# Seven-product gates also in layer 0's items 5 to 7, with all sixteen weight sums spread over other stages

**Trace summary.** One profiled execution on the slowest core, in us unless ns is written; L12 is line 12 of the kernel. 1 busy time (PEld: TensorE's weight loads), 2 busy tenths in 40 slices (PEclk: granted clock), 3 DMA queues, 4 the chain that ended last, 5 costly groups with the idle time before them and its releaser, 6 DMA issues.

```text
span 3373.0 us, 61266 instructions; the slowest of 8 cores (3341.0 to 3373.0 us)
## 1 busy us (share of the span) xinstructions
PE 3258.9 (97%) x17819; PEld 1648.9 (49%) x17819; DVE 2321.9 (69%) x3497; ACT 1728.8 (51%) x3678; POOL 1215.5 (36%) x1496
## 2 busy tenths in 40 slices
PE   5998999999999999999999999999999999999999
PEld 2443444444443444445556654545445454545555
DVE  4674756757575674758575878686867778686866
ACT  4553535545354553546364555463645546364644
POOL 2342323326244362534232334333323334233322
PEclk8999999999999999999999999999999999999999
DMA  9999987759789696988967664647465564747574
GB/s 186 193 186 214 202 212 189 211 174 216 205 201 229 176 206 196 220 218 218 241 193 246 210 210 141 214 144 230 157 201 171 158 209 132 232 147 238 188 236 151
DMA packets 172434, 666.25 MB, mean 198 GB/s; under 512 B 37232, under 2 KB 68624, under 8 KB 126032
## 3 DMA queue, kind: packets, MB, share of 16 engines
q1 hardware_dynamic: 144736, 575.23, 53.8%
q0 software_dynamic: 26336, 87.04, 18.0%
q10 hardware_dynamic: 1040, 0.07, 0.0%
HBM read 676.47 MB, written 97.18 MB: 229 GB/s over the span
## 4 chain that ended last, share of the span: by engine, by line
PE 78%; DMA 10%; DVE 4%; issue 4%; POOL 2%; ACT 2%; SPq 1%; DVEq 0%; ACTq 0%; POOLq 0%
PE psb L846 29%; PE psb L668 17%; PE psb L788 6%; PE psb L813 5%; PE psb L759 4%; PE psb L511 4%; DMA PT<-wun 3%; PE psb L542 3%; DMA wslot<-wun 3%; PE psb L797 2%; PE psb L803 2%; PE psb L738 1%; PE psb L732 1%; DMA wsh<-PT 1%; DMA xmid<-x 1%
## 5 line engine op out<-in xcount | busy, mean ns | idle before, releaser
L846 PE MATMUL psb<-xn,wslot 128*128 128x512 bf16 (+3 forms) x6336 | 1258.1, 360 | 6.6 <-DVE gv L1492 2.7
L846 PEld LDWEIGHTS psb<-xn,wslot 128*128 128x128 bf16 x6336 | 611.5, 97 | 646.7 <-issue 14.2
L1152 ACT ACTIVATE gv<-psb,pv 128x512 f32<-128x512 f32 (+3 forms) x792 | 583.2, 740 | 357.2 <-PE psb L846 356.2
L668 PE MATMUL psb<-actT,wslot 128*128 128x512 bf16 (+3 forms) x3168 | 656.9, 363 | 24.1 <-DVE actT L1497 13.8
L1489 DVE SCALAR_TENSOR_TENSOR gv<-psb,pv,gv 128x511 f32<-128x511 f32 (+3 forms) x792 | 554.6, 700 | 135.9 <-ACT histp L1156 89.7
L1492 DVE SCALAR_TENSOR_TENSOR gv<-psb,pv,gv 128x510 f32<-128x510 f32 (+3 forms) x792 | 556.2, 702 | 84.6 <-DVE gv L1489 2.8
L668 PEld LDWEIGHTS psb<-actT,wslot 128*128 128x128 bf16 x3168 | 302.5, 98 | 370.5 <-issue 79.4
L1750 POOL TENSOR_TENSOR actT<-gv 128x512 bf16<-128x512 f32 (+3 forms) x360 | 424.2, 1178 | 1.1 <-issue 1.1
L1758 POOL TENSOR_TENSOR gv<-gv,corr 128x4 f32<-128x4 f32 x396 | 84.7, 214 | 862.9 <-DVE gv L1492 862.6
L1142 ACT ACTIVATE gv<-gv 128x512 f32<-128x512 f32 (+3 forms) x396 | 235.0, 593 | 125.2 <-POOL gv L1758 124.8
L788 PE MATMUL psb<-xn,wslot 128*128 128x512 bf16 (+3 forms) x1280 | 277.3, 359 | 4.9 <-DMA wslot<-wun 4.9
(11 more groups left out here) (146 smaller groups left out, 3682.7 us busy)
## 6 DMA issues: line engine op xcount, KB each, us to landing
wslot<-wsc SPq DMA_DIRECT2D x287, 1024.0 KB, 7.0
wslot<-wsc SPq DMA_DIRECT2D x129, 704.0 KB, 5.3
wslot<-wsh SPq DMA_DIRECT2D x64, 896.0 KB, 6.4
wslot<-wun POOLq DMA_DIRECT2D x43, 1024.0 KB, 17.1
wsc<-wslot SPq DMA_DIRECT2D x20, 1024.0 KB, 13.5
wsc<-wun POOLq DMA_DIRECT2D x80, 256.0 KB, 10.0
x<-xT SPq DMA_DIRECT2D x48, 256.0 KB, 10.1
xmid<-x SPq DMA_DIRECT2D x48, 256.0 KB, 5.7
```

Source lines behind the costliest of these rows:

```text
L668: ins = e.matmul(out=psb[b][:, 0:N], lhsT=wd[:, k, :], rhs=actT[:, k, 0:N], start=(k == 0), stop=(k == 21))
L846: ins = e.matmul(out=psb[b][:, 0:N], lhsT=wu[:, k, o:o + 128], rhs=xb[:, k, 0:N], start=(k == 0), stop=(k == 7))
L1152: e.activation(out=gv[:, 2 * ub + half, 0:N], in_=psb[b][:, 0:N], func=ACTF.Identity, bias=pvc(l, OFF_CB + c, 1), scale=pvc(l, OFF_CW[2] + ...
```

**Old kernel.**

| what | value |
|---|---|
| median of three runs | 3407.38 us |
| profiled execution, its own time | 3374.67 us |
| its span, slowest core | 3373.0 us |
| cores | 3341.0 to 3373.0 us, mean granted clock 0.989 to 0.992 |
| PE / DVE / ACT / POOL busy | 97% / 69% / 51% / 36% |
| DMA moved | 666.25 MB, mean 198 GB/s |
| load of one f32 gate block (1 MB), issue to landing, median of 8 | 19.4 us |

**Task.**

```python
for l in range(2):                                  # two layers, x is (frames, 1024)
    xn = rms_norm(x, norm_mix)
    proj = xn @ w_in        # q 512 | k 128 | v 128 | pool_in 512 | gates 2 x 1024
    a  = sliding-window attention(q, k, v)          # (T, 512)
    pl = multi-scale pooling mixer(pool_in)         # (T, 512)
    ya, yb = a @ w_br_attn, pl @ w_br_pool          # (T, 1024) each
    g = sigmoid(gates + gate_bias)
    x = x + (g[0] * ya + g[1] * yb) @ w_out
    h = causal_conv3(rms_norm(x, norm_ffn) @ w_up)  # (T, 5632)
    x = x + (gelu(h[:, :2816]) * h[:, 2816:]) @ w_down
```

**Modification.** The seven-product scheme is also used in items 5, 6 and 7. Sixteen weight blocks are summed instead of eight: blocks 0 to 7 (layer 0's) in items 1 to 4, blocks 8 to 15 (layer 1's) in items 5, 6, 7 and 9. In items with plain gates (1 to 4 and 9) one block is loaded at the start of the gate stage and summed at its steps 1 to 3, and the other is loaded ahead of the up-projection and summed at pairs 2 to 7. In items 5 to 7 both are summed in the up-projection, at pairs 2 to 7 and 9 to 14; the second is loaded after unit 4 of the up-projection, as before. In seven-product items the output projection begins four blocks instead of three before it needs the last gate result, and the next item's norm sum stands after the second of them.

```diff
@@ -186,7 +186,7 @@
     xmid = nc.dram_tensor("xmid", [D, NTOK + TS], F32, kind="Internal").ap()
     wsc = nc.dram_tensor("wsc", [2 * NU, 128, UEL], BF16, kind="Internal").ap()
 
-    wsh = nc.dram_tensor("wsh", [8, 128, 3584], BF16, kind="Internal").ap()
+    wsh = nc.dram_tensor("wsh", [16, 128, 3584], BF16, kind="Internal").ap()
 
     es = ExitStack()
     with es:
@@ -306,12 +306,13 @@
 
         def seven_products(g):
 
-            return g["l"] == 1 and not g["lead"]
+            return g["l"] == 1 and not g["lead"] or g["l"] == 0 and g["it"] > 4 and not g["final"]
 
         MIXP = 6
 
 
-        SUMS = {3: (0, 1), 4: (2, 3), 5: (4, 5), 6: (6, 7)}
+
+        SUMS = {1: (0, 1), 2: (2, 3), 3: (4, 5), 4: (6, 7), 5: (8, 9), 6: (10, 11), 7: (12, 13), 9: (14, 15)}
 
 
         STREAM, RELEASE = [], []
@@ -338,11 +339,11 @@
 
         def from_input(un):
             it, u = un
-            return u == "wb" or (items[it]["l"] == 0 and it <= UIDX[u] % 3)
+            return u == "wb" or (items[it]["l"] == 0 and u[0] != "h" and it <= UIDX[u] % 3)
 
         def written_back(un):
             it, u = un
-            return u != "wb" and items[it]["l"] == 0 and it == UIDX[u] % 3
+            return u != "wb" and u[0] != "h" and items[it]["l"] == 0 and it == UIDX[u] % 3
 
         def unit(w, it, u):
 
@@ -817,14 +818,13 @@
             def out_proj(g, n):
                 it = g["it"]
                 bs = []
-                for m in range(2):
+                for m in range(4 if seven_products(g) else 2):
+                    if m == 2 and n:
+                        norm_sum(n["it"], "n1")
                     bs.append(begin(it, "out", m))
                     out_part(g, m, bs[m], 0, 7)
-                if n:
+                if n and not seven_products(g):
                     norm_sum(n["it"], "n1")
-                if seven_products(g):
-                    bs.append(begin(it, "out", 2))
-                    out_part(g, 2, bs[2], 0, 7)
                 for m in range(len(bs)):
                     out_part(g, m, bs[m], 7, 8)
                 if n and n["lead"]:
@@ -1583,9 +1583,10 @@
                 s, n, l = SLOT[(it, u)], usize(u), items[it]["l"]
                 released(w, i)
                 if u[0] == "h":
-                    w.wait_ge(h_out.sem, h_out.at(int(u[1])))
-                    w.wait_ge(h_cast.sem, h_cast.at(int(u[1])))
-                    e.dma_start(out=wslot[s][:, 0:n], in_=wsh[int(u[1])]).then_inc(w_in[s].tick(it, u), 16)
+                    c = 8 * l + int(u[1])
+                    w.wait_ge(h_out.sem, h_out.at(c))
+                    w.wait_ge(h_cast.sem, h_cast.at(c))
+                    e.dma_start(out=wslot[s][:, 0:n], in_=wsh[c]).then_inc(w_in[s].tick(it, u), 16)
                     return
                 if l == 0:
                     first = (UIDX[u] % 3, u)
@@ -1634,6 +1635,9 @@
                     return
                 sq = sqb[n % NSQ][:, 0:N]
                 if m == 1:
+                    for i, c in ((it - 2, 1), (it - 1, 0)):
+                        if ni == "n1" and i in SUMS and (c or not seven_products(items[i])):
+                            w.wait_ge(hsum.sem, hsum.at(SUMS[i][c], 5))
                     e.tensor_tensor(out=acc[:, 0:N], in0=sqb[(n - 1) % NSQ][:, 0:N], in1=sq, op=ALU.add).then_inc(summed.tick(it, ni, m), 1)
                     return
                 w.wait_ge(summed.sem, summed.at(it, ni, m - 1))
@@ -1699,10 +1703,12 @@
                 w.wait_ge(P.full[b], u)
                 e.tensor_copy(out=Vcar[0][:], in_=Vw[:, ti, :]).then_inc(carried.tick(it, "v"), 1)
 
-            def weight_sums(m, i):
+            def weight_sums(m, i, it):
 
                 a11, a12, a21, a22 = sums_in[:, 0:4, 0, :], sums_in[:, 4:8, 0, :], sums_in[:, 0:4, 1, :], sums_in[:, 4:8, 1, :]
                 w.wait_ge(h_in.sem, h_in.at(m))
+                w.wait_ge(summed.sem, summed.at(it, "n2", 7))
+                w.wait_ge(edge_c.sem, edge_c.at(it))
                 if i == 0:
                     e.dma_start(out=wsh[m][:, 0:1024].rearrange("p (k c) -> p k c", k=8), in_=sums_in[:, :, 0, :]).then_inc(h_cast.tick(m, 0), 16)
                     e.dma_start(out=wsh[m][:, 1024:1536].rearrange("p (k c) -> p k c", k=4), in_=a22).then_inc(h_cast.tick(m), 16)
@@ -1728,8 +1734,6 @@
                 w.wait_ge(c_pv.sem, c_pv.at(0))
                 w.wait_ge(edged.sem, edged.at(it - 1, 21))
                 w.wait_ge(summed.sem, summed.at(it, "n2", 7))
-                if it - 1 in SUMS:
-                    w.wait_ge(hsum.sem, hsum.at(SUMS[it - 1][1], 5))
                 if hid == "s":
                     w.wait_ge(c_hist.sem, c_hist.at(1))
                 else:
@@ -1758,8 +1762,10 @@
                     e.tensor_tensor(out=v, in0=v, in1=cv[:, :, j, :], op=ALU.add).then_inc(edged.tick(it, j), 1)
                     if 0 < j < 21:
                         product(j - 1)
-                    if it in SUMS and j % 10 in (2, 3, 4, 5, 6, 7) and j < 20:
-                        weight_sums(SUMS[it][j // 10], j % 10 - 2)
+                    if it in SUMS and 1 < j < 8:
+                        weight_sums(SUMS[it][0 if seven_products(g) else 1], j - 2, it)
+                    if it in SUMS and seven_products(g) and 8 < j < 15:
+                        weight_sums(SUMS[it][1], j - 9, it)
                     if j % 2:
                         f = j // 2
                         casts(g, 1 if f % 2 else 2)
@@ -1793,6 +1799,9 @@
                 for m in range(8):
                     if seven_products(g) and 0 < m <= MIXP:
                         mix(g, m - 1)
+                    if it in SUMS and not seven_products(g) and 0 < m < 4:
+                        weight_sums(SUMS[it][0], 2 * m - 2, it - 1)
+                        weight_sums(SUMS[it][0], 2 * m - 1, it - 1)
                     early = (0, 0, 1, 1, 1, 1, 2, 2)[m]
                     for _ in range(early if seven_products(g) else 0 if m < 3 else 1 if m == 3 else 2):
                         if todo:
@@ -1926,10 +1935,9 @@
 
                 b, u = P.of(it, "ao", len(items[it]["tiles"]) - 1)
                 w.wait_ge(P.full[b], u)
-                if m > 0:
-                    w.wait_ge(hsum.sem, hsum.at(m - 1, 5))
-                    w.wait_ge(h_cast.sem, h_cast.at(m - 1))
-                src = wun[NU + UIDX[f"g{m // 2}"]].rearrange("p (k b a c) -> p k b a c", k=8, b=2, a=2)
+                w.wait_ge(hsum.sem, hsum.at(m - 1, 5))
+                w.wait_ge(h_cast.sem, h_cast.at(m - 1))
+                src = wun[m // 8 * NU + UIDX[f"g{m % 8 // 2}"]].rearrange("p (k b a c) -> p k b a c", k=8, b=2, a=2)
                 e.dma_start(out=sums_in, in_=src[:, :, :, m % 2, :]).then_inc(h_in.tick(m), 16)
 
             def store_sums(m):
@@ -1958,9 +1966,13 @@
                 it, n = g["it"], nxt(g)
                 if n and n["lead"]:
                     load_keys(n)
+                if it in SUMS and not seven_products(g):
+                    load_gate_weights(it, SUMS[it][0])
                 for u in [f"h{m}" for m in range(8)] if seven_products(g) else ["g0", "g1", "g2", "g3"]:
                     after(it, u)
                 after(it, "ya")
+                if it in SUMS and not seven_products(g):
+                    store_sums(SUMS[it][0])
                 if n and n["lead"]:
                     pool_matrix(n)
                 after(it, "out0")
@@ -1971,18 +1983,20 @@
                     if n["lead"]:
                         after(n["it"], "wb")
                     states_out(n)
+                if it in SUMS:
+                    load_gate_weights(it, SUMS[it][0 if seven_products(g) else 1])
                 if it == 2:
                     for l in range(2):
                         e.dma_start(out=vs_o[l, 0:128 - TS, :], in_=cv_d[l, TS:128]).then_inc(st_cp.tick("v", l), 16)
                         e.dma_start(out=kcp_o[l], in_=cktm_d[l, TS:128, :]).then_inc(st_cp.tick("k", l), 16)
-                if it in SUMS:
-                    load_gate_weights(it, SUMS[it][0])
                 for f in range(11):
                     after(it, f"up{f}")
-                    if it in SUMS and f == 4:
+                    if it in SUMS and not seven_products(g) and f == 5:
+                        store_sums(SUMS[it][1])
+                    if it in SUMS and seven_products(g) and f == 4:
                         store_sums(SUMS[it][0])
                         load_gate_weights(it, SUMS[it][1])
-                    elif it in SUMS and f == 9:
+                    if it in SUMS and seven_products(g) and f == 8:
                         store_sums(SUMS[it][1])
                 conv_out(g)
                 far = items[it + 2] if it + 2 < NI else None
```

**Forecast.** PE was taken to set the end (busy 189.5 of 190 us where it has no outside wait). Terms -8.8 - 11.8 + 12 + 4 + 2 = -2.6 us gave a stated 3402 us, range 3370 to 3430.

**Effect.** The edit cost 1.2% of the run time.

The changed kernel took 3438.36 us (median of four runs), the kernel before 3402.24 us on the same chip. The ratio is 1.0117, with a 95% interval from 1.0074 to 1.0161: the change makes the kernel slower by 1.2%, 36 us by these medians and some 40 by the ratio. Some executions of either kernel, in which the cores of one die show a lower granted clock, take longer; the ratios leave those out, and the traces are compared on core 5 and on cores 4 to 7, whose clock after the change was 0.985 where the other die's was 0.970.

What follows compares the result with a forecast made beforehand.

Steps and rivals of the forecast that it cites:

- Seven products save 8.8 us: Gate stages of items 5 to 7: seven products save 3.2 us each in items 5 and 6, about 2.4 in 7.
- The gaps behind items 3 and 4 go, 11.8 us: Down-projections of items 3 and 4: the second block is loaded before the up-projection, so 5.9 us go in each.
- The second block of items 5 to 7, asked for three pairs earlier, makes POOL stand 10 us longer and costs 12 us in all: Up-projections of items 5 to 7: POOL's longer stand costs 3 us an item, plus 3 us for item 7's new sums.
- The gate-stage blocks of items 1 to 4 and 9 cost 4 us, since POOL is idle there: Before the first norm add: landing (19.4 us) and sums (some 8) fill POOL's idle 29.72 us; 4 us includes delayed conversion loads.
- The larger weights beside the conversions, 2 us: Items 5 to 7: the larger seven-product weights, moved beside the weight conversions, may cost 2 us.
- The strongest way to a slower kernel: Gate stages: POOL stands for late blocks, delaying squares and PE by 6 us in each of five items; about 3435 us.

**Why the prediction was wrong.**

The forecast was 3402 us with a range from 3370 to 3430, a hair faster than before (its own terms gave 3404.8); the kernel took 3438.36 us, by the ratio 1.2% more than before. The main cause is that weight blocks are asked for before they have landed, on POOL, whose program is in order, so that the norm adds and products behind them come late and PE stands. With five of the sixteen blocks left out (the gate-stage blocks of items 1 and 2, the second of item 7, both of item 9) the ratio to the kernel before fell from 1.0124 to 1.0018. With all of POOL's work kept and only the loads of four of them, and so the waits, taken away, it was 1.0033. With the gate-stage sums moved behind the norm adds, at the same bytes, item 9's gate stage and output projection went from 43.7 back to 31.1 us, so it is the wait and not the traffic that costs the time there.

- *Seven products save 8.8 us.* The gate stages did shrink as forecast, from 41.4 to 38.3 us in items 5 and 6, and by 2.2 in item 7. With plain gates and everything else unchanged the kernel was 5 us slower than the change by the medians, not 8.8; the intervals of the two ratios overlap, so this size is rough. Item 7 took 165.7 us with plain gates and 166.0 with seven products, so nothing of the gain was left there.
- *The gaps behind items 3 and 4 go, 11.8 us.* Right: these items fell from 201.2 and 201.7 to 195.3 and 195.4 us, 12.2 together.
- *The second block of items 5 to 7, asked for three pairs earlier, makes POOL stand 10 us longer and costs 12 us in all.* POOL did not stand longer. In items 5 and 6 it stood 9.7 to 11.8 us for this block, where it had stood 9.5 to 11.6 before: issued at the same place, the block landed 10 us earlier. These items ended 3.7 and 2.6 us shorter than before, where the terms gave about nothing. Item 7, which had no sums before, grew by 17.0 us, where the terms gave 3.6: the forecast priced it like its neighbours. But its pairs of 384 columns take 2.6 us where theirs take 3.5, and the first load, the sums, the conversion out of the one buffer and the second load are a chain that doesn't shrink with them: the block landed 45 us into a stage that had taken 57.2. Asking three pairs earlier was not the fault in item 7 either: with the sums put back to pairs 12 to 17 item 7 still took 164.4 us. Behind the chain stand POOL's other transfers: with the wait for the second block taken away the item was still at 159.8 us, and on the cores where POOL then waited over 9 us for conversions of weights the up-projection took 70.5 us or more, where it waited 2 us or less 61.0 at most.
- *The gate-stage blocks of items 1 to 4 and 9 cost 4 us, since POOL is idle there.* This is the step that failed most: items 1, 2 and 9 grew by 9.8, 3.8 and 13.4 us, 27 in all. With the loads of their gate-stage blocks left out they gave back 20.3 us of it, so the term of 4 us was too small by about 16. The forecast took POOL's idle 29.72 us from item 4, a gate stage of 41 us, and a median landing time of 19.4 us from issue. It didn't ask when SP would issue the load, nor how long each item's gate stage is. In item 1 the transfer took 10 us, but SP issued it 37 us into the stage, having waited 29.5 us for a store; the trace of the kernel before has this wait too, 31.5 us. In item 9 it landed 17 us into a gate stage that had taken 22 us, and the sums stood until 26 us. In items 3 and 4 the same block fitted as forecast, and cost nothing. The other 6.7 us of the 27 stand in item 9: 3 in its gate stage, where POOL still makes the sums, and 4 in its up-projection, where the second block is summed, for which the forecast had no term in items 1, 2 and 9.
- *The larger weights beside the conversions, 2 us.* No run shows a cost of their own; items 5 and 6 came out shorter than before.
- *The strongest way to a slower kernel* named this mechanism and 3435 us, but spread as 6 us over each of five items and left outside the range. It came in three of the five, with item 7 beside them. So the mechanism was seen and priced too low in the forecast itself, and that 3435 us came so near is luck: 17 of the 44 us of the longer items came from item 7, in whose gate stage no block is summed.

What stays open: in items 1 and 7 no run takes the wait away and keeps the bytes, so what traffic adds there is argued from the traces. In item 1 with the sums behind the norm adds PE waited 16.3 us for weights, 14.6 before the change; in item 7 PE waited for no weights. Why the second block lands sooner when POOL asks for it sooner is open too.

**What to carry to other kernels.**

Work that is hung into an idle stretch of an in-order engine must be priced at its worst item, not at a typical one. Take the time when its input is issued, which another engine's queue decides, and compare it with the shortest stage and with the first operation that stands behind it. Where two blocks share one buffer, the second's place is set by the chain of load, use, copy out and load again, and moving its use by a few steps doesn't help. Putting the sums behind what the critical engine waits for frees that stretch, but check what the later release of the buffer starts: here it gave back only 6 to 8 us of the kernel's time.

**What the runs showed of the hardware.**

- A 1 MB load of a weight block landed 10.3 us after its issue in item 1, with a DMA share of 0.91 over the item, and 17.3 us after it in item 7 with the second block's sums at pairs 12 to 17; the median before the change was 19.4 us. In item 1 its lateness was a late issue.
- The time from issue to landing was no constant of the transfer. In items 5 and 6, issued at the same place, the second block landed 23 to 24 us after issue before the change, when POOL asked for it at pair 12, and 13 to 15 us after issue with the change, when POOL asked at pair 9; POOL stood about 10 us for it both times.
- Fewer waits of one kind uncovered another: with the second block's load gone, POOL waited 9.5 us in item 7 on core 0 for the weight conversions that it starts itself, where it had waited for none of them with the load in place.
- The granted clock was lower behind a gap of PE: with the change it was 1.00 in item 7's up-projection from 1529.62 to 1571 us, then PE stood 10.79 us, and over the next 17.16 us it was 0.92 on average. In these 17.16 us PE made 96 matmuls of 384 columns, where before the change 352 of them took 57.36 us, which is 15.6 for 96.
